# A diffusion trunk layer with expert retrieval: attention, value and gate products of two token tiles computed in a later stage

## The chip, the cores and the metric

The kernel runs on one core of one Trainium2 chip. The metric is device time in microseconds (us), the median over several executions of the same program; the kernel before has three. A profile is one further execution recorded by the hardware profiler, with a time of its own. TensorE has two clock levels, 1.2 and 2.4 GHz; the profile gives the granted clock of a stretch as a share of the higher one.

## What is computed

One layer for 384 tokens of width 1024: 128 context tokens (tile 0) and 256 latent tokens (tiles 1 and 2). Cut to what matters:

```python
h = rmsnorm(x, norm_attn) * (1.0 + sc_a) + sh_a
da_q, da_k, da_v, dn_q, dn_k, dn_v, dn_z, dn_b, dn_a = split(h @ w_in)
q, k = rope(da_q), rope(da_k)              # latent tokens only
o_da = diff_attention(q, [ctx_k, k], [ctx_v, v], lam)      # latent; context tokens see themselves
o_dn, s_f, s_b = deltanet_mixer(short_conv(dn_q, dn_k, dn_v), dn_z, ...)   # both directions
x = x + g_a * (concat(o_da, o_dn) @ w_out)
h = rmsnorm(x, norm_ffn) * (1.0 + sc_f) + sh_f
# PEER: 8 heads, 16 experts of 16384 for each token and head
eidx, gates = top_k over sums of two top_k(h @ w_pq @ sub_keys)
coef = gates * gelu(h . expert_u[eidx])
x = x + g_f * sum(coef * expert_v[eidx])
y = rmsnorm(x, norm_out)
```

Each token needs 128 rows of `expert_u` and 128 of `expert_v`, each of 1024 float32. Everything is float32.

## The kernel before, in words

Tokens are in three tiles of 128, one token per partition. One program serves five queues: TensorE (PE), VectorE (DVE), ScalarE (ACT), GpSimd (POOL) and the queue of SyncE (SP). The order of the work on PE, DVE, ACT and POOL is fixed ahead of time by a list scheduler in the file: `layer_steps` and its helpers name the steps with estimated lengths and what each comes after, and `place` puts the steps, by rank, into the first free time of their engines. `EARLIER` raises the rank of a few steps. Each engine then runs its own list strictly in order, and semaphores carry the dependences.

The steps that matter here:

- **Weight chunks.** Weights arrive as chunks of 128x4096 float32 (2048 KB) on SP's queue in the order of the list `CHUNKS`, into a ring `wring` of two places. A chunk is asked for when the chunk two before it has had its last use (`last_use`).
- **Tokens' products.** `token(c, t)` multiplies tile t with chunk c of the attention's query, key and value columns (c = 0, 1, 2) or with the gate z of the DeltaNet group (c = 3). Before, chunk c is loaded once and used for t = 0, 1, 2. `rope(t)` (on POOL) turns queries and keys of tiles 1 and 2, `da_turn(t)` transposes them, `score`, `a_turn` and `value` are the attention itself.
- **DeltaNet.** `channels`, `silu` and `c_turn` make the short convolution of all tiles, `gate_in` and `decay` its gates, `qk_turn` the transposes. The six (tile, direction) units run as three pairs (`PAIRS`): both directions of tile 0 first, then (1,0) with (2,1), then (2,0) with (1,1). A unit is `dn_scale`, `dn_decay`, `dn_scores`, seven levels of `dn_p` and `dn_t` that solve a triangular system, then `dn_w`, `dn_v`, `dn_o`, `dn_s`.
- **Output and choice.** For each tile `head_norm`, `z_gate`, `o_turn`, `w_out`, `resid`, `norm`, `x_turn`; then `query` (h @ w_pq) and `key_score` on PE and `top_key`, `pair_sums`, `top_pair`, `places`, `chosen`, `experts`, `slot_gates` on DVE choose the experts for four heads (half of the tile's 128 slots) at a time. `expert_rows` transposes the numbers for the second kind of row.
- **Rows.** POOL asks for the expert rows by indirect DMA, 128 rows (512 KB) at a time; such a request is called a row request below, and there are 768, numbered from 0 in the order of `GATHERS`: 64 of `expert_u` for the first half of tile 0 (`gu(0,0..63)`), 64 of `expert_v` (`gv`), 64 and 64 for the second half, then the same for tiles 1 and 2. A `gu` request is consumed by `dot` on DVE, four `gv` requests by one `v_batch` on PE, which needs the coefficients of its half (`coef`, after its 64 dots).
- **Homes of rows.** A request needs a free home of 4 KB per partition. There are 21: 0 to 11 in the buffer `big` (0 to 7 of them also hold the DeltaNet units' operands), 12 to 19 in `wring`, 20 in `hT`. `STAGES` says which homes a request may use by its number: requests 0 to 23 only homes 8 to 11; 24 to 127 homes 8 to 20; 128 to 159 homes 8 to 11 and 20; 160 to 223 also 4 to 7; from 224 on 0 to 11 and 20. While `wring` holds rows no weight chunk can be loaded.

Of the kernel before, what the change touches and what calls it, by code (L numbers as in the profile page):

```python
# [11 lines left out]
P = 128  # L12
# [47 lines left out]
STAGES = [(24, [8, 9, 10, 11]), (128, list(range(8, 21))), (160, [8, 9, 10, 11, 20]),  # L60
          (224, [4, 5, 6, 7, 8, 9, 10, 11, 20]), (2 * SLOTS * NT, list(range(12)) + [20])]
# [64 lines left out]
class Signal:  # L126
# [11 lines left out]
    def at(self, *key):  # L138
# [5 lines left out]
EARLIER = {("slot_gates", 1, 0): 50.0, ("value", 2, 3): 100.0, ("value", 1, 3): 100.0, ("x_turn", 1, 1): 100.0,  # L144
           ("slot_gates", 0, 0): 100.0, ("v_batch", 0, 0, 15): 100.0, ("slot_gates", 0, 1): 50.0}
# [149 lines left out]
def layer_steps(plan):  # L295
# [28 lines left out]
    for b in range(12):  # L324
# [9 lines left out]
    add(("decay",), ("PE", 0, 0.8, ("decay",), 3), [("ACT", 0, 1.0, ("decay",)), ("DVE", 0, 4.0, ("decay",))],  # L334
        after=[("gate_in",), ("c_turn", 11)])
    for t in range(NT):
        add(("qk_turn", t), ("PE", 0, 1.1, ("qk_turn", t), 2), ("ACT", 1.25), after=[("decay",)])
    for c in range(4):
        for t in range(NT):
            add(("token", c, t), ("PE", 0, 7.0, ("token", c, t), 1), ("ACT", 0.62),  # L340
                after=mixed + [("load", "da", c, 0) if c < 3 else ("load", "z", 0, 0),
                               ("@", 1, ("token", c, t - 1)) if t else None])
    add(("caches",), ("POOL", 0, 1.2, ("token", 2, 0)), after=[("token", 2, 0), ("token", 1, 0)])
    for t in (1, 2):
        add(("rope", t), ("POOL", 7.5), after=[("token", 0, t), ("token", 1, t), ("rope", t - 1) if t == 2 else None])
    for t in range(NT):
        add(("da_turn", t), ("PE", 0, 1.1, ("da_turn", t), 2), ("ACT", 1.25),
            after=[("rope", t) if t else ("token", 1, 0), ("token", 0, t)])
# [1804 lines left out]
```

## Time and profile before

| | |
|---|---|
| three runs, median | 1488.08 us (1482.41 to 1489.67) |
| profiled execution: time | 1485.91 us |
| its span, first to last instruction | 1483.8 us |
| busy: PE, DVE, POOL, ACT | 838.8, 800.3, 775.1, 263.9 us |
| moved by DMA | 491.30 MB, mean 331 GB/s |
| row requests (software queue) | 404.28 MB |
| weights and other loads on SP's queue | 85.62 MB |
| first row request asked for | 358.54 us |
| last row request asked for | 1464.12 us |

A busy time is the sum over the engine's instructions; it says nothing about which engine sets the end. The span is 2.1 us shorter than the execution's time, and all positions below are in us from the span's start.

### The profile page before, as it was taken

How to read it: one execution, taken by the hardware profiler on the slowest of the kernel's cores; microseconds unless marked ns; L12 is line 12 of the kernel's file. 1: busy time of each engine (PE TensorE's matmuls, PEld its weight loads, DVE VectorE, ACT ScalarE, POOL GpSimd, SP SyncE). 2: the span in 40 equal slices, each digit the busy share in tenths (PEclk: the TensorE clock that was granted, in tenths of full speed). 3: DMA queues.
4: the chain of work that ended last, by engine and by line, in shares of the span. 5: the costliest groups of instructions: out<-in, count | busy, mean ns of one | idle time of the engine just before them, and what ended most of it. 6: DMA issues, size and time to landing. Idle time of an engine off the chain costs nothing.

```text
span 1483.8 us, 14131 instructions
## 1 busy us (share of the span) xinstructions
PE 838.8 (57%) x4990; PEld 493.7 (33%) x4990; DVE 800.3 (54%) x1885; ACT 263.9 (18%) x615; POOL 775.1 (52%) x820
## 2 busy tenths in 40 slices
PE   5899999984296766668568015581154004510244
PEld 2565568674285326357215001181011001100010
DVE  1551312228798727774605896069983992069501
ACT  3243315331033322123101001100010001000000
POOL 0000600022577765644675667767677776777673
PEclk8999999997598999879769558896588557865587
DMA  9211325573897999999999999999999999999996
GB/s 351 108 63 78 128 80 205 226 292 136 302 409 295 373 401 345 346 367 364 336 410 418 410 410 409 409 414 410 409 409 405 409 409 409 409 409 410 408 395 271
DMA packets 120292, 491.30 MB, mean 331 GB/s; under 512 B 13344, under 2 KB 14240, under 8 KB 115360
## 3 DMA queue, kind: packets, MB, share of 16 engines
q0 software_dynamic: 111056, 404.28, 69.8%
q1 hardware_dynamic: 9024, 85.62, 14.7%
q8 instruction: 40, 0.66, 0.2%
q10 hardware_dynamic: 144, 0.52, 0.1%
q14 instruction: 28, 0.23, 0.0%
HBM read 487.74 MB, written 2.62 MB: 330 GB/s over the span
## 4 chain that ended last, share of the span: by engine, by line
DMA 30%; PE 27%; POOL 24%; issue 10%; DVE 8%; ACT 1%; SPq 0%; POOLq 0%; DVEq 0%; ACTq 0%
PE bank L1306 24%; POOL big L971 13%; DMA big<-in_eu,consts 12%; POOL big L960 6%; DMA big<-in_ev,rowT 4%; DMA big<-in_ev,idx 3%; DVE big L1999 3%; DMA big<-in_eu,idx 3%; DMA wring<-in_wch 3%; POOL wring L971 2%; PE bank L1421 2%; DMA hT<-in_ev,idx 1%; DMA hT<-in_eu,idx 1%; POOL hT L971 1%; PE bank L1312 1%
## 5 line engine op out<-in xcount | busy, mean ns | idle before, releaser
L1999 DVE CUSTOM_DVE_ANT_0 big<-big,hnow 128x1024 f32<-128x1024 f32 x326 | 395.5, 1220 | 221.4 <-DMA big<-in_eu,consts 185.1
L1306 PE MATMUL bank<-big,W 128*32 128x512 f32 x1256 | 237.7, 808 | 175.6 <-DMA big<-in_ev,rowT 88.7
L960 POOL DMA_INDIRECT big<-in_eu,consts x236 | 221.1, 937 | 93.4 <-DVE consts L1999 44.6
L971 POOL DMA_INDIRECT big<-in_ev,rowT x196 | 188.5, 962 | 97.7 <-issue 54.9
L1312 PE MATMUL bank<-consts 128*128 128x128 f32 x6 | 2.7, 442 | 292.9 <-DVE consts L2014 292.9
L1306 PE MATMUL bank<-hT,wring 128*128 128x128 f32 (+1 forms) x960 | 156.7, 326 | 11.5 <-DVE hT L1676 5.5
L1306 PEld LDWEIGHTS bank<-big,W 128*32 128x32 f32 x1256 | 50.9, 131 | 329.8 <-issue 313.2
L1306 PEld LDWEIGHTS bank<-hT,wring 128*128 128x128 f32 x960 | 127.9, 199 | 41.7 <-issue 11.6
L960 POOL DMA_INDIRECT big<-in_eu,idx x90 | 84.9, 943 | 107.1 <-DVE coef L1999 54.3
L971 POOL DMA_INDIRECT big<-in_ev,idx x118 | 110.7, 939 | 45.8 <-issue 32.9
L1306 PE MATMUL bank<-big 128*128 128x128 f32 x720 | 94.4, 279 | 14.3 <-DVE big L1797 12.7
L1312 PEld LDWEIGHTS bank<-consts 128*128 128x128 f32 x6 | 1.1, 176 | 296.8 <-DVE consts L2014 296.8
L1306 PEld LDWEIGHTS bank<-big 128*128 128x128 f32 x720 | 86.2, 192 | 22.9 <-DVE big L1797 15.5
L1306 PE MATMUL bank<-hT,W 128*32 128x512 f32 x124 | 82.8, 806 | 14.9 <-DMA big<-in_ev,rowT 8.5
L1306 PE MATMUL bank<-wring,hT 128*128 128x512 f32 x192 | 86.6, 608 | 0.7 <-DMA wring<-in_wch 0.7
L871 POOL TENSOR_TENSOR gate<-tok,consts 128x512 f32<-128x512 f32 x2 | 2.8, 1385 | 151.9 <-ACT tok L986 151.9
L1306 PE MATMUL bank<-wring,W 128*32 128x512 f32 x348 | 60.2, 734 | 20.7 <-DMA wring<-in_ev,rowT 6.8
L986 ACT ACTIVATE big<-bank 128x512 f32<-128x512 f32 x88 | 52.1, 596 | 80.9 <-PE bank L1306 79.9
L1797 DVE TENSOR_TENSOR big<-bank,masks 128x512 f32<-128x512 f32 x42 | 28.6, 688 | 59.0 <-PE bank L1421 59.0
L1306 PEld LDWEIGHTS bank<-wring,hT 128*128 128x128 f32 x192 | 36.9, 195 | 44.4 <-issue 43.2
L1999 DVE CUSTOM_DVE_ANT_0 hT<-hT,hnow 128x1024 f32<-128x1024 f32 x33 | 40.2, 1218 | 16.1 <-DMA hT<-in_eu,idx 10.3
L2025 DVE TENSOR_TENSOR sq<-bank,gate 128x512 f32<-128x512 f32 x6 | 4.1, 689 | 81.8 <-PE bank L1306 81.7
(269 smaller groups left out, 1259.7 us busy)
## 6 DMA issues: line engine op xcount, KB each, us to landing
wring<-in_wch SPq DMA_DIRECT2D x37, 2048.0 KB, 8.7
big<-in_eu,consts POOLq DMA_INDIRECT x236, 11.6
big<-in_ev,rowT POOLq DMA_INDIRECT x196, 7.4
big<-in_ev,idx POOLq DMA_INDIRECT x118, 9.1
xs<-in_x SPq DMA_DIRECT2D x1, 1536.0 KB, 7.0
skr<-in_subk SPq DMA_DIRECT2D x6, 256.0 KB, 6.9
out_y<-xs SPq DMA_DIRECT2D x3, 512.0 KB, 6.7
big<-in_eu,idx POOLq DMA_INDIRECT x90, 6.1
```

Of the source, the lines that this page charges most:

```text
L871: nc.gpsimd.tensor_tensor(tv[0], half(0), table(C_COS), ALU.mult)
L960: nc.gpsimd.indirect_dma_start(row(slot), None, eu, bass.IndirectOffsetOnAxis(ap=idx[t][:, n:n + 1], axis=0)).then_inc(rows_in[slot], 16)
L971: nc.gpsimd.indirect_dma_start(row(slot), None, ev, bass.IndirectOffsetOnAxis(ap=rowT[t][:, n:n + 1], axis=0)).then_inc(rows_in[slot], 16)
L986: nc.scalar.activation(out, ps(*job)[:, 0:n] if src is None else src, func, **kw).then_inc(*reads(sig, key, *job))
L1306: return nc.tensor.matmul(out, lhsT, rhs, start=first, stop=last)
L1312: ins = nc.tensor.transpose(b[:, i * P:(i + 1) * P], src[:, i * P:(i + 1) * P], ident)
L1421: ins = nc.tensor.matmul(b[:, s], l[:, s], ident if r is None else r[:, s], start=False, stop=True, skip_group_check=True)
L1797: V.tensor_tensor(heads(PM[pi][d]), heads(ps(*job)[:, :]), rep(level_mask(d, lv), 4), ALU.mult).then_inc(*reads(p_ready, (t, d, lv), *job))
L1999: V.tensor_tensor_reduce(row(slot), row(slot), hnow[:, :], 1.0, 0.0, ALU.mult, ALU.add, coef[t % 2][:, n:n + 1]).then_inc(dot_ready, 1)
L2025: ins = V.tensor_tensor(sq[:, :], acc[h][:, :], gate[:, v, s], ALU.mult)
```

## The change

The products of tiles 1 and 2 with chunks 0, 1, 2 and z leave the stage ahead of the first row request. Their four chunks are loaded a second time, after tile 0's last `pq` chunk and ahead of tile 1's `out` chunks, and only then `token(c, 1)` and `token(c, 2)` run. What hangs on them goes along: `rope` moves from POOL to DVE, in four pieces (tile, query or key); the transposed q and k of the DeltaNet units of tiles 1 and 2 now lie in `gate` instead of in `big`, so that `keep_qk` on POOL (which copied them out) is gone; the row homes in `wring` wait for the last of the deferred products; tile 0's and tile 1's choice get buffers of their own (`E`, `hT[:, 2]`, `gsm`), so that `hT` of tiles 1 and 2 stays whole until the deferred products have read it; attention of tile 1 comes after tile 0's second half has been chosen. `STAGES` and `EARLIER` have new numbers.

```diff
+DEFER = (0, 1, 2, 3)
+def token_chunk(c, t):
+    return ("da" if c < 3 else "z", c % 3, int(t > 0 and c in DEFER))
 CHUNKS = ([("mod", m, 0) for m in range(4)] + [("dn", i, 0) for i in range(3)] + [("da", c, 0) for c in range(3)]
...
           + [("out", 0, 0), ("out", 1, 0), ("mod", 10, 0), ("mod", 11, 0)] + [("pq", i, 0) for i in range(4)]
+          + [token_chunk(c, 1) for c in DEFER]
           + [(kind, i, t) for t in (1, 2) for kind, count in (("out", 2), ("pq", 4)) for i in range(count)])
...
-STAGES = [(24, [8, 9, 10, 11]), (128, list(range(8, 21))), (160, [8, 9, 10, 11, 20]),
-          (224, [4, 5, 6, 7, 8, 9, 10, 11, 20]), (2 * SLOTS * NT, list(range(12)) + [20])]
+STAGES = [(24, [8, 9, 10, 11]), (144, [8, 9, 10, 11, 12, 13, 14, 15, 16, 17, 18, 19, 20]), (152, [8, 9, 10, 11, 20]), (256, [4, 5, 6, 7, 8, 9, 10, 11, 20]), (768, [0, 1, 2, 3, 4, 5, 6, 7, 8, 9, 10, 11, 20])]
...
-        last_use.update({("z", 0, 0): ("tok", 3, 2)})
-        last_use.update({("da", c, 0): ("tok", c, 2) for c in range(3)})
+        last_use.update({token_chunk(c, t): ("tok", c, t) for c in range(4) for t in range(NT)})
...
                 elif slot >= ROWS:
                     pool.wait_ge(*product.at("pq", 3, 0))
                     pool.wait_ge(*product.at("h2", 0, 1))
+                    if slot < ROWS + 8:
+                        for c in DEFER:
+                            pool.wait_ge(*product.at("tok", c, 2))
...
-                    pool.wait_ge(*kept.at())
...
+            def rope(t, w):
+                dve.wait_ge(*tok_ready.at(w, t))
...
+                V.tensor_tensor(t0, hi, table(C_SIN), ALU.mult)
+                link(V.tensor_tensor(t1, lo, table(C_SIN), ALU.mult))
+                V.tensor_tensor(lo, lo, table(C_COS), ALU.mult)
+                link(V.tensor_tensor(hi, hi, table(C_COS), ALU.mult))
+                V.tensor_tensor(lo, lo, t0, ALU.subtract)
+                V.tensor_tensor(hi, hi, t1, ALU.add).then_inc(*roped.next(t, w))
```

The new numbers move other steps too. Three places show what the prediction speaks of.

On PE, from level 0 of tile 0's second unit on. A row `wring,hT 128x512 x8` is one `token` step, `ident` with the row behind it one `dn_p`, and the other rows of `big` are `dn_t`. Before:

```order
L1421 MATMUL bank<-consts,big 128x128 x4
L1312 MATMUL bank<-consts,big 128x128 x4
L1306 MATMUL bank<-wring,hT 128x512 x8
L1312 MATMUL bank<-consts,big 128x128 x4
L1306 MATMUL bank<-ident 128x512
L1421 MATMUL bank<-big 128x128 x4
L1306 MATMUL bank<-ident 128x512
L1421 MATMUL bank<-big 128x128 x4
L1306 MATMUL bank<-big 128x128 x8
L1306 MATMUL bank<-wring,hT 128x512 x8
L1306 MATMUL bank<-big 128x128 x8
```

After:

```order
L1412 MATMUL bank<-consts,big 128x128 x4
L1300 MATMUL bank<-consts,big 128x128 x4
L1294 MATMUL bank<-wring,hT 128x512 x8
L1300 MATMUL bank<-consts,big 128x128 x4
L1294 MATMUL bank<-ident 128x512
L1412 MATMUL bank<-big 128x128 x4
L1294 MATMUL bank<-ident 128x512
L1412 MATMUL bank<-big 128x128 x4
L1294 MATMUL bank<-big 128x128 x16
```

Before, `token(2,2)` and `token(3,2)` stand here; after, the first `wring,hT` row is `token(3,0)`, the last of tile 0's own, and the units' levels follow each other without such a step.

On PE, at tile 0's last queries (`hT,wring 128x128`) and behind them; `consts,hT` is `h_turn(0)`, `consts,E` is `expert_rows(0,0)`. Before:

```order
L1306 MATMUL bank<-hT,wring 128x128 x64
L1306 MATMUL bank<-consts,big 128x128 x8
L1306 MATMUL bank<-tok 128x128 x4
L1312 MATMUL bank<-consts,big 128x128 x4
L1306 MATMUL bank<-tok 128x128 x4
```

After:

```order
L1294 MATMUL bank<-hT,wring 128x128 x64
L1300 MATMUL bank<-consts,hT 128x128 x8
L1294 MATMUL bank<-wring,hT 128x512 x8
L1300 MATMUL bank<-consts,E 128x128
L1294 MATMUL bank<-wring,hT 128x512 x24
L1294 MATMUL bank<-consts,big 128x128 x4
L1294 MATMUL bank<-wring,hT 128x512 x32
```

Where PE went on to the second pair's decay and scores, it now runs eight `token` steps first.

On POOL, from the first row request on. After:

```order
L893 TENSOR_TENSOR big<-big,gate 128x512
L942 DMA big<-in_eu,idx 128x1024 x24
L890 COPY small<-big 128x4
L893 TENSOR_TENSOR big<-big,gate 128x512
L942 DMA wring<-in_eu,idx 128x1024 x8
L942 DMA hT<-in_eu,idx 128x1024
```

Before, the same 24 requests to `big` are followed at once by the first eight to `wring`; now a `dn_decay` stands between them, and the first one to `wring` (request 24) waits for all eight deferred products, with everything behind it on POOL.

## Rows read from the trace of the kernel before

**Rows 1.** Windows: busy us (and instructions) by engine, granted clock, DMA share, GB/s.

```profile
117.60:358.50 240.90, 226.14 (x1314) 157.19 (x1314) 73.13 (x225) 82.13 (x177) 35.09 (x33) 0.96 0.40 153
358.50:399.60 41.10, 2.24 (x9) 1.98 (x10) 26.84 (x50) 1.67 (x5) 22.61 (x24) 0.50 0.85 286
399.60:459.00 59.40, 55.40 (x443) 53.57 (x443) 56.32 (x99) 19.30 (x33) 42.59 (x46) 0.95 0.95 368
459.00:550.70 91.70, 61.94 (x402) 28.32 (x402) 56.65 (x204) 30.25 (x82) 68.49 (x72) 0.87 0.95 365
550.70:611.00 60.30, 38.34 (x280) 33.41 (x279) 44.03 (x78) 16.89 (x36) 29.97 (x32) 0.91 0.94 340
611.00:770.60 159.60, 112.25 (x665) 68.40 (x665) 82.38 (x223) 31.04 (x66) 91.00 (x96) 0.79 0.96 367
770.60:1473.00 702.40, 246.67 (x1519) 96.93 (x1519) 410.04 (x914) 43.41 (x106) 484.05 (x512) 0.70 1.02 407
```

**Rows 2.** The page's DMA queues: packets, MB, share of 16 engines.

```profile
q0 software_dynamic: 111056, 404.28, 69.8%
q1 hardware_dynamic: 9024, 85.62, 14.7%
```

**Rows 3.** Timeline of POOL: row requests 0 and 24.

```profile
358.54 1.04 POOL L960 DMA_INDIRECT big<-in_eu,idx  x1 [39.75 <-DVE params L1980]
...
399.69 0.94 POOL L960 DMA_INDIRECT wring<-in_eu,idx  x1 [0.30 <-issue]
```

**Rows 4.** The chain that ended last, around tile 0's choice: start, us, what.

```profile
331.17 0.88 DVE hT L1888 x4
...
358.04 0.24 DVE params L1980
```

**Rows 5.** Timeline of PE: two channel blocks, token steps, `da_turn`, two queries, two `dn_decay`.

```profile
98.98 10.49 PE L1306 MATMUL bank<-hT,wring 128*128 128x384 f32 x32
...
137.60 16.53 PE L1306 MATMUL bank<-wring,hT 128*128 128x512 f32 x32
...
211.97 7.03 PE L1306 MATMUL bank<-wring,hT 128*128 128x512 f32 x16
...
234.25 2.78 PE L1312 MATMUL bank<-consts,tok 128*128 128x128 f32 x24
...
313.46 16.15 PE L1306 MATMUL bank<-hT,wring 128*128 128x128 f32 x128 [0.58 <-ACT hT L1035]
...
346.73 1.95 PE L1306 MATMUL bank<-consts,big 128*128 128x128 f32 x16
```

**Rows 6.** Timeline of DVE: the last channel block's taps, first and last of `gate_in`.

```profile
110.55 2.59 DVE L1691 SCALAR_TENSOR_TENSOR big<-big,params 128x386 f32<-128x386 f32 x4
138.07 0.18 DVE L1703 TENSOR_SCALAR small<-small 128x24 f32<-128x24 f32 x1 [24.93 <-ACT small L986]
...
145.97 0.18 DVE L1714 SCALAR_TENSOR_TENSOR small<-small 128x24 f32<-128x24 f32 x1
```

**Rows 7.** DMA issues in 240:350: count, KB each, median us to landing.

```profile
wring<-in_wch SPq DMA_DIRECT2D x11, 2048.0 KB, 8.3
```

**Rows 8.** DMA issues in 540:770, the same columns.

```profile
wring<-in_wch SPq DMA_DIRECT2D x6, 2048.0 KB, 9.7
```

**Rows 9.** Timeline of POOL: row requests 64, 201 and 256.

```profile
459.02 0.98 POOL L971 DMA_INDIRECT wring<-in_ev,rowT  x1 [4.97 <-DVE rowT L1990]
...
693.77 0.93 POOL L971 DMA_INDIRECT big<-in_ev,rowT  x1 [15.31 <-PE bank L1306]
...
770.68 0.94 POOL L960 DMA_INDIRECT big<-in_eu,consts  x1 [0.31 <-issue]
```

**Rows 10.** Timeline of DVE: a product of two operands of 512 columns.

```profile
270.70 0.68 DVE L1857 TENSOR_TENSOR sq<-xo 128x512 f32<-128x512 f32 x1
```

**Rows 11.** Timeline of DVE: dot 63 of tile 0, then `coef(0,0)`.

```profile
472.23 1.22 DVE L1999 CUSTOM_DVE_ANT_0 wring<-wring,hnow 128x1024 f32<-128x1024 f32 x1
...
474.53 0.23 DVE L2014 TENSOR_TENSOR consts<-coef,params 128x128 f32<-128x128 f32 x1
```

More of the change, by code:

```diff
@@ L302, in layer_steps @@
         if back and back[0] != "mod":
-            after += {"dn": [("channels", 4 * back[1] + i) for i in range(4)], "da": [("token", back[1], t) for t in range(NT)],
-                      "z": [("token", 3, t) for t in range(NT)], "out": [("w_out", back[2], back[1])],
+            after += {"dn": [("channels", 4 * back[1] + i) for i in range(4)],
+                      "da": [("token", back[1], t) for t in range(NT) if token_chunk(back[1], t) == back],
+                      "z": [("token", 3, t) for t in range(NT) if token_chunk(3, t) == back], "out": [("w_out", back[2], back[1])],
                       "pq": [("query", back[1], back[2])]}[back[0]]
@@ L333, in layer_steps @@
         after=mixed + [("c_turn", 7)])
[L334 removed]
+    add(("decay",), ("PE", 0, 0.8, ("decay",), 3), [("ACT", 0, 1.0, ("decay",)), ("DVE", 0, 1.6, ("decay",))],
         after=[("gate_in",), ("c_turn", 11)])
+    for t in (1, 2):
+        add(("key_scale", t), ("DVE", 1.3), after=[("decay",)])
     for t in range(NT):
[L337 removed]
+        add(("qk_turn", t), ("PE", 0, 1.1, ("qk_turn", t), 2), ("ACT", 1.25),
+            after=[("key_scale", t) if t else ("decay",), ("resid", 0, 1) if t == 2 else None])
     for c in range(4):
@@ L356, in layer_steps @@
                 add(key, [("DVE", 0, 1.1), ("PE", 0.5, 0.5, key, 1)], ("ACT", 0.65),
-                    after=[("mod_turn", (5, 11)[w]), ("resid", 2 * v, 1) if w else ("rope", 2), before])
+                    after=[("mod_turn", (5, 11)[w]), ("resid", 2 * v, 1) if w else None, before]
+                    + ([(k, 2 - v, d) for k in ("dn_scores", "dn_qg") for d in range(2)] if w or v else []))
     delta_steps(add)
@@ L459, in choice_steps @@
                    ("key_score", 3, 0) if (i, t) == (1, 1) else None])
-        add(("top_key", i, t), ("DVE", 5.7), after=[("key_score", i, t), ("dn_done", 2, 0) if t else None,
-                                                    ("z_gate", 0) if t else None])
+        add(("top_key", i, t), ("DVE", 5.7), after=[("key_score", i, t), ("dn_done", 2, 0) if t == 2 else None,
+                                                    ("z_gate", 0) if t else None]
+                + [("token", c, u) for c in range(4) for u in (1, 2) if t == 1])
     for hh in range(2):
@@ L469, in choice_steps @@
             add(("chosen", t, hh, w), ("DVE", 3.8), after=[("places", t, hh)])
-        add(("experts", t, hh), ("DVE", 0.6), after=[("chosen", t, hh, 0), ("chosen", t, hh, 1)])
+        add(("experts", t, hh), ("DVE", 0.6), after=[("chosen", t, hh, 0), ("chosen", t, hh, 1)]
+            + [("dn_decay", u, d) for u in (1, 2) for d in range(2) if t])
         add(("slot_gates", t, hh), ("DVE", 0.6), after=[("experts", t, hh), ("slot_gates", t, 0) if hh else None,
@@ L486, in expert_steps @@
         elif slot >= ROWS:
-            after += [("query", 3, 0), ("h_turn", 0)]
+            after += [("query", 3, 0), ("h_turn", 0)] + [("token", c, 2) for c in DEFER if slot < ROWS + 8]
         elif slot < 8:
@@ L973, in v_rows @@
                                              ).then_inc(rows_in[slot], 16)
-            run("POOL", {"token": token, "rope": rope, "dn_scale": dn_scale, "dn_decay": dn_decay, "dn_w": dn_w, "keep_qk": keep_qk,
+            run("POOL", {"token": token, "dn_scale": dn_scale, "dn_decay": dn_decay, "dn_w": dn_w,
                  "first_states": first_states, "gu": u_rows, "gv": v_rows})
```

133 lines of the change are left out of this document (62 added, 71 removed).

## Prediction

> **What bounds the kernel now.** I first read the windows by stage [rows 1]. The reader should see two regimes. Up to the first row request PE sets the pace: it is busy for 226.1 of the 240.9 us between 117.6 and 358.5, while the DMA engines move 153 GB/s. From then on the DMA engines set it: from 770.6 to 1473.0 they run at a share of 1.02 and 407 GB/s, and PE, DVE and POOL all have idle time. Between the two lie 412 us (358.5 to 770.6) in which the rate is 286 to 368 GB/s. The queues [rows 2] say what that traffic is: 404.28 MB of row requests, 0.526 MB for each of 768. The windows from 358.5 to 1473.0 add up to 432.0 MB (each rate times its length), which at 407 GB/s would need 1061 us; the stretch lasts 1114.5. So the kernel is a stage of PE, then a DMA stage with 53 us of unfilled time, nearly all ahead of 770.6.
>
> The second reading is where requests start [rows 3]: request 0 at 358.54, after POOL had waited 39.75 us for DVE to finish tile 0's choice, and request 24, the first into `wring`, at 399.69. The third is the chain behind request 0 [rows 4]: DVE works without a gap from 331.17 to 358.28, and what released it is PE's two queries from 313.46 on [rows 5]. Ahead of these, PE's list is what the path consists of.
>
> The time is therefore the moment of the first requests, plus what the stages up to request 256 lose, plus a fully used DMA stage. The change touches the first two and adds bytes.
>
> **A: the first request.** Eight token steps leave the list ahead of it. One takes 7.03 us (16 matmuls); two that ran under a lower clock took 16.53 together [rows 5]. These two, `token(1,1)` and `token(0,2)`, are among the eight, so 6 x 7.0 + 16.5 = 58.5 us. Two of three `da_turn` go, 1.9 of 2.78 us, and two `gate` transposes, eight matmuls of 0.116 us (2.78 / 24), 0.9 us: 61.3 in all. One `dn_decay` comes in ahead of the first query: half of 1.95, 1.0 us [rows 5].
>
> Against that stands lost cover. Before, token steps lay under `gate_in`, which keeps DVE and ACT from 138.07 to 146.15 [rows 6]. After, only the last channel block and some transposes stand there, and DVE convolves that block behind `gate_in`. So 8.1 us, then the taps (3.0: four in 2.59 and a first one of about the same length), then `silu` on ACT (about 2), 13 us in sum, lie between `gate_in` on PE and the last `c_turn`; PE has one channel block (half of 10.49) and three short transposes in that time, about 7 us. I add 6 us of idle PE. Bounds: 0, if the scheduler's order fills it, and 18, if in the units' levels, which lose their token steps too, another 12 us are exposed. I stay at the low end for the levels: two units run interleaved, so that while DVE and ACT work on one PE has the other's products. From the first query to request 0 I keep the 45.1 us of before (313.46 to 358.54): the first half of the first choice starts earlier, but the second query, which ends it, does not. A = -61.3 + 1.0 + 6 = -54.3, request 0 at 304.2.
>
> **B: request 24.** Before, 24 requests through four homes took 41.2 us. After, request 24 waits for all eight deferred products. The first query starts at 259.2 (313.46 - 54.3); four queries take 32.3 us (16.15 for two), and the key scores, a `dn_scores` and `h_turn`, 28 matmuls of 0.116 us with a copy between, 4 more: PE is free at about 296. Eight token steps are 56 us. The second loads: the first two chunks are asked for when query places come free, ahead of the token steps; the third and fourth are asked for when the first and second have had their last use, and land 9.7 us later beside row requests (8.3 without them) [rows 7, 8], while PE has one step of 7.0 in hand: 2.7 us of waiting each, 5.4. With a `dn_decay` between: 296 + 56 + 5.4 + 1.0 = 358.4, against 399.69. So -41.3 at request 24, and B = +13.0. It can't be much less: by 358 the engines have to move 24 requests and the last two chunks, 16.8 MB, 41 us at 407 GB/s after 304.2. That is the lower bound (B = 0); the upper is 20, if the fourth chunk lands only 9.7 us after the third.
>
> Bytes: four chunks of 2048 KB are 8.4 MB, or 20.6 us at 407 GB/s. I cost them at nothing beyond the 5.4 us, since they fall into a stage that leaves room: in 304 to 358 the engines can move 22 MB and need at most 21. Landing 1.4 us later beside row requests shows that both kinds share the engines. The Trainium skill (Trainium Kernel Development and Optimization, section Key Constraints) says that DMAs issued from SP and from POOL run on the same 16 engines and interleave. By that rule the second loads are never free where the engines are full, and the sum would be poorer by the whole 20.6 us; it is a rival below.
>
> **C: requests 24 to 256.** Before, 371 us. Four places change. Request 64 waited 4.97 us for DVE's copy of the row numbers, which stood behind dot 56 [rows 9]; it now stands ahead of dot 0: -5. `coef(0,0)` came right behind dot 63 (473.45 to 474.53) [rows 11]; now the scaling, decay and scores of the third pair stand between, with a round trip over PE and ACT: about 10 us, of which half was paid before between dots: +5. Requests 128 to 159 had five homes and took 60.3 us, 1.88 each, against 1.43 to 1.49 in the two stages before [rows 1]; now only 8 requests have five: 24 x 0.43 = -10, bounded by 0, since two chunk loads (10 us) fall there too; I take -7. Requests 160 to 255 took 159.6 us with one wait of 15.31 for the `v_batch` that frees homes [rows 9]; tile 1's output and query now come some 17 dots later, attention of tile 2 stands behind them, and homes 0 to 3 open later: 0 to +20, taken at +5, since PE has 47 us idle there. `rope` on DVE is 24 products of 256 columns, half of 0.68 us each [rows 10], 8 us; three of its four pieces stand where DVE waits for request 24 anyway. If that cover were gone they cost 6. C = -2, from -15 to +25.
>
> **D: from request 256 on** homes and order are as before, and the engines are full; at 770.68 POOL waited for nothing [rows 9]. 0.
>
> Sum: -54.3 + 13.0 - 2 = -43.3. The profiled execution took 1485.9 (span 1483.8 and 2.1 around it), which is 2.2 below the median of the three runs, 1488.1, and inside their range. Prediction: **1443 us**. Check by bytes: 440.4 MB after 304.2 at 407 GB/s would end at 1386; I say 1430, so 44 us stay unfilled, against 53 before. The floor with nothing unfilled is 1386 + 12.9 (1473.0 to the execution's end) = 1399.
>
> **Rivals.**
>
> *Given back downstream.* Three ways. The second loads come wholly on top: -43.3 + 20.6, 1463; for it speaks a share of 0.85 to 0.96 in all stages from 358.5 to 770.6, against it that request 24 waits for PE and not for bytes. Or PE's 61 us, moved into the stretch with the waits, end half on the chain: 1473; but PE was busy for 270 of 412 us there, so 142 were free. Or the levels of tile 0's units don't shrink by their four token steps (28 us), because DVE and ACT round trips set them: 1471; against it, DVE is busy for 73 of 241 us there.
>
> *Slower: the clock.* While PE was idle, 2.24 us busy in 41.1, its granted clock was 0.50, the level of 1.2 GHz; with 94% busy it was 0.96 [rows 1]. If the deferred steps, with their waits for chunks, ran at the lower level, one takes 14 us, request 24 comes at 296 + 112 + 1 = 409 and the time is 1485.9 + 9.6 - 2 = 1493. It decides from 12.2 us a step on (then request 24 stands at its old place). Against it: the steps follow queries, and no gap among them is longer than a landing. The Trainium skill (TensorE: Matmul & The Clock Gate, section Part 1: The HAM clock gate) calls the slow clock the default, which activity releases. By that rule steps that stand back to back run at 2.4 GHz, as I assume.
>
> *More.* The unfilled 53 us shrink further, as the second half's numbers are ready earlier: 1399 to 1425.
>
> **Chances.** The forecast (1425 to 1458) 0.60; given back downstream (1458 to 1480) 0.18: loads 0.07, levels 0.06, PE 0.05; more 0.10; the clock 0.12, half of it in a milder form that ends within 0.5% of before and half above. What a measurement of this kernel can tell from no change is about 0.5% (7 us). Faster 0.88, same 0.06, slower 0.06. The range 1418 to 1470 leaves out the slow half of the second case, the clock, and the far end of the fourth: 0.2.
>
> **What would show it.** A: request 0 at 298 to 316, PE busy above 85% from the last channel block to the queries. B: the eight steps at about 7 us each, PE waiting twice for a chunk, POOL's one long wait at the first request into `wring`, some 10 us, released by ACT or PE; request 24 near 358. C: no wait for row numbers at request 64; requests 128 to 159 in some 50 us; request 256 near 727. D: 512 requests in 702 us. Wrong it would be by a clock of 0.5 under the deferred steps, by request 0 after 325 with PE idle in the levels, or by request 201 waiting over 30 us.

## The result, and the profile after

The changed kernel takes 1450.97 us (median of 9 executions, 1448.41 to 1459.24), the kernel before 1486.92 on the same chips (10 executions): ratio 0.9775, 95% interval 0.9751 to 0.9798. That is 36 us faster where 43 were forecast, inside the range. The profiled execution took 1448.0 us, with a span of 1445.8.

The windows by stage come first, with the same columns and cut at the same row requests as [rows 1] (0, 24, 64, 128, 160 and 256).

```profile
117.60:301.30 183.70, 170.73 (x1138) 126.19 (x1138) 75.86 (x227) 64.63 (x139) 19.93 (x21) 0.99 0.63 236
301.30:357.00 55.70, 52.04 (x131) 23.96 (x130) 32.56 (x60) 7.27 (x12) 24.33 (x26) 0.97 0.84 302
357.00:411.00 54.00, 46.33 (x371) 44.41 (x370) 52.38 (x98) 17.75 (x30) 40.15 (x43) 0.94 0.97 369
411.00:509.70 98.70, 64.41 (x452) 35.42 (x451) 60.72 (x194) 22.01 (x51) 67.68 (x72) 0.86 0.85 328
509.70:570.50 60.80, 47.27 (x319) 39.73 (x318) 43.14 (x81) 19.06 (x45) 30.20 (x32) 0.86 0.93 355
570.50:730.50 160.00, 107.20 (x650) 64.41 (x653) 87.34 (x242) 40.88 (x96) 90.89 (x97) 0.86 0.97 378
730.50:1433.00 702.50, 251.41 (x1535) 99.98 (x1527) 409.73 (x914) 42.25 (x104) 482.25 (x512) 0.70 1.02 406
```

The PE stage is 57 us shorter (183.7 for 240.9), still with PE busy 93% of it. In the second stage PE now works for 52.0 of 55.7 us at a granted clock of 0.97, where it had 2.2 of 41.1 at 0.50 [rows 1]. The last stage is the same to 0.1 us, with 406 GB/s for 407. The one that got longer besides the second is requests 64 to 128, 98.7 us for 91.7, at a lower DMA share.

The page's DMA queues answer to [rows 2]:

```profile
q0 software_dynamic: 111056, 404.28, 71.4%
q1 hardware_dynamic: 9600, 94.01, 16.8%
```

The row requests are the same; SP's queue moves 8.39 MB more, the four second loads.

The timeline of POOL shows row requests 0, 12, 24, 64, 77, 128, 160, 201, 256 and 767, and ahead of 77 four products of the DeltaNet's third pair:

```profile
301.33 1.04 POOL L942 DMA_INDIRECT big<-in_eu,idx  x1 [38.77 <-PE bank L1294]
...
329.93 0.94 POOL L942 DMA_INDIRECT big<-in_eu,idx  x1 [9.15 <-DVE coef L2013]
...
357.09 1.00 POOL L942 DMA_INDIRECT wring<-in_eu,idx  x1 [3.46 <-PE bank L1294]
...
410.99 0.94 POOL L953 DMA_INDIRECT wring<-in_ev,rowT  x1 [0.30 <-issue]
...
429.39 1.05 POOL L877 TENSOR_TENSOR big<-dn_tok,small 128x512 f32<-128x512 f32 x1
430.39 1.04 POOL L879 TENSOR_TENSOR big<-dn_tok,small 128x512 f32<-128x512 f32 x1
431.39 1.04 POOL L877 TENSOR_TENSOR big<-dn_tok,small 128x512 f32<-128x512 f32 x1
432.38 1.03 POOL L879 TENSOR_TENSOR big<-dn_tok,small 128x512 f32<-128x512 f32 x1
...
446.04 1.00 POOL L953 DMA_INDIRECT wring<-in_ev,rowT  x1 [8.22 <-PE bank L1294]
...
509.75 0.94 POOL L942 DMA_INDIRECT wring<-in_eu,idx  x1 [0.30 <-issue]
...
570.55 0.94 POOL L942 DMA_INDIRECT big<-in_eu,idx  x1 [0.30 <-issue]
...
645.85 0.93 POOL L953 DMA_INDIRECT big<-in_ev,rowT  x1 [14.46 <-PE bank L1294]
...
730.50 0.94 POOL L942 DMA_INDIRECT big<-in_eu,consts  x1 [0.31 <-issue]
...
1424.17 0.94 POOL L953 DMA_INDIRECT big<-in_ev,idx  x1 [0.30 <-issue]
```

The 38 us of span come from these starts. Request 0 is 57.2 us earlier than in [rows 3], request 24 42.6, request 256 40.2 ([rows 9]), request 767 39.9; the stretch from there to the end is 21.6 us for 19.7. Request 64 no longer waits (4.97 in [rows 9]). Request 77 is the new wait: it starts 35.0 us after request 64 (22.2 before) and 17.6 after request 76 (7.0 before); in these 17.6 us POOL works on the pair's steps for some 8 and is idle for 8.2.

The timeline of PE answers to [rows 5]: the deferred token steps, first one, then three, then four.

```profile
294.17 7.13 PE L1294 MATMUL bank<-wring,hT 128*128 128x512 f32 x16 [0.36 <-DMA wring<-in_wch]
301.14 0.27 PE L1300 MATMUL bank<-consts,E 128*128 128x128 f32 x1
301.35 20.87 PE L1294 MATMUL bank<-wring,hT 128*128 128x512 f32 x48
...
326.77 29.43 PE L1294 MATMUL bank<-wring,hT 128*128 128x512 f32 x64 [3.66 <-DMA wring<-in_wch]
```

They run at some 7 us each, PE waits once for a chunk, and the last is done at 356.2, 0.9 us ahead of request 24. What stands between dot 63 and `coef(0,0)` shows in the timeline of DVE:

```profile
426.41 1.21 DVE L2013 CUSTOM_DVE_ANT_0 wring<-wring,hnow 128x1024 f32<-128x1024 f32 x1
...
427.89 0.68 DVE L1768 TENSOR_TENSOR big<-rowT,small 128x512 f32<-128x512 bf16 x1
...
428.82 5.15 DVE L1768 TENSOR_TENSOR big<-rowT,small 128x512 f32<-128x512 bf16 x1
...
436.32 0.16 DVE L1781 TENSOR_TENSOR small<-bank,small 128x4 f32<-128x4 f32 x1 [1.24 <-PE bank L1294]
...
440.24 0.23 DVE L2028 TENSOR_TENSOR consts<-coef,params 128x128 f32<-128x128 f32 x1
```

In [rows 11] the product of the coefficients came 2.3 us after the start of dot 63; now it comes 13.8 after it. The second L1768 row is the same operation as the first and takes 5.15 us instead of 0.68, over the four POOL rows above.

### The profile page after: what moved, and what is told of

Its sections match the earlier page's. It is cut to its first block, busy times and chain, and to the rows that moved or that the text cites. A ratio compares the mean times of both kernels' runs of the same rounds, so it can differ in the third digit from the quotient of the medians.

```text
span 1445.8 us, 14182 instructions
## 1 busy us (share of the span) xinstructions
PE 837.8 (58%) x4990; PEld 492.4 (34%) x4990; DVE 811.3 (56%) x1909; ACT 263.8 (18%) x615; POOL 756.7 (52%) x806
## 3 DMA queue, kind: packets, MB, share of 16 engines
q1 hardware_dynamic: 9600, 94.01, 16.8%
## 4 chain that ended last, share of the span: by engine, by line
DMA 29%; POOL 18%; PE 10%; issue 8%; DVE 4%; ACT 1%; POOLq 0%; DVEq 0%; ACTq 0%
DMA big<-in_eu,consts 11%; PE bank L1294 10%; POOL big L953 8%; DMA big<-in_ev,rowT 8%; POOL big L942 7%; DMA big<-in_ev,idx 7%; DVE big L2013 2%; POOL wring L953 2%; DMA hT<-in_ev,rowT 2%; DMA big<-in_eu,idx 2%; POOL hT L953 1%; DMA wring<-in_eu,idx 1%; POOL hT L942 1%; DVE big L1811 0%; ACT E L1160 0%
## 5 line engine op out<-in xcount | busy, mean ns | idle before, releaser
L2013 DVE CUSTOM_DVE_ANT_0 big<-big,hnow 128x1024 f32<-128x1024 f32 x318 | 386.0, 1220 | 209.4 <-DMA big<-in_eu,consts 170.7
L1294 PE MATMUL bank<-big,W 128*32 128x512 f32 x1256 | 233.9, 801 | 179.4 <-DMA big<-in_ev,rowT 89.4
L1294 PE MATMUL bank<-hT,wring 128*128 128x128 f32 (+1 forms) x960 | 160.5, 331 | 12.6 <-DVE hT L1668 5.7
L942 POOL DMA_INDIRECT big<-in_eu,idx x82 | 77.4, 944 | 97.9 <-DVE coef L2013 45.9
L1294 PE MATMUL bank<-big 128*128 128x128 f32 x720 | 99.3, 288 | 13.8 <-DVE big L1811 9.7
L1294 PEld LDWEIGHTS bank<-big 128*128 128x128 f32 x720 | 90.4, 200 | 22.6 <-DVE big L1811 12.0
L877 POOL TENSOR_TENSOR big<-dn_tok,small 128x512 f32<-128x512 f32 x6 | 7.2, 1208 | 131.7 <-DVE small L1713 131.6
L1294 PE MATMUL bank<-wring,W 128*32 128x512 f32 x348 | 57.4, 715 | 23.1 <-DMA wring<-in_ev,rowT 13.9
L953 POOL DMA_INDIRECT wring<-in_ev,rowT x39 | 36.7, 941 | 20.5 <-issue 10.4
```

What stands on the lines that cost most here:

```text
L877: nc.gpsimd.tensor_tensor(heads(VB[pi][d]), v4, col(beta[:, t, c4], P), ALU.mult).then_inc(*dn_pool.next("vb", t, d))
L942: nc.gpsimd.indirect_dma_start(row(slot), None, eu, bass.IndirectOffsetOnAxis(ap=idx[t][:, n:n + 1], axis=0)).then_inc(rows_in[slot], 16)
L953: nc.gpsimd.indirect_dma_start(row(slot), None, ev, bass.IndirectOffsetOnAxis(ap=rowT[t][:, n:n + 1], axis=0)).then_inc(rows_in[slot], 16)
L1294: return nc.tensor.matmul(out, lhsT, rhs, start=first, stop=last)
L2013: V.tensor_tensor_reduce(row(slot), row(slot), hnow[:, :], 1.0, 0.0, ALU.mult, ALU.add, coef[t % 2][:, n:n + 1]).then_inc(dot_ready, 1)
```

## Experiments

Each is the changed kernel with the edit shown. Ratios are to the kernel before on the same chip (changed kernel: 0.9775); positions are of one profiled execution each.

| kernel | request 0 | 24 | 128 | 256 | median us | ratio, 95% interval |
|---|---|---|---|---|---|---|
| before | 358.5 | 399.7 | 550.7 | 770.7 | 1486.92 | 1 |
| changed | 301.3 | 357.1 | 509.7 | 730.5 | 1450.97 | 0.9775 (0.9751 to 0.9798) |
| e_nodefer | 358.3 | 398.5 | 548.8 | 772.4 | 1488.22 | 1.0032 (1.0019 to 1.0045) |
| e_z | 340.4 | 381.7 | 530.3 | 758.0 | 1471.45 | 0.9901 (0.9866 to 0.9936) |
| e_two | 337.1 | 378.2 | 525.6 | 751.3 | 1462.96 | 0.9834 (0.9797 to 0.9871) |
| e_three | 321.6 | 368.9 | 518.4 | 743.8 | 1460.16 | 0.9846 (0.9821 to 0.9870) |
| e_shortload | 305.1 | 354.4 | 505.6 | 729.4 | 1445.77 | 0.9738 (0.9714 to 0.9762) |
| e_shorttok | 307.5 | 358.4 | 514.8 | 736.2 | 1455.83 | 0.9811 (0.9793 to 0.9829) |
| e_shortboth | 305.7 | 349.0 | 504.9 | 730.6 | 1446.63 | 0.9746 (0.9723 to 0.9770) |
| e_split1 | 305.1 | 355.6 | 511.8 | 734.8 | 1451.86 | 0.9778 (0.9760 to 0.9795) |
| e_stages | 304.6 | 359.1 | 517.7 | 741.7 | 1459.94 | 0.9834 (0.9814 to 0.9854) |
| e_c77 | 308.1 | 361.5 | 513.3 | 737.2 | 1452.66 | 0.9779 (0.9747 to 0.9810) |
| e_c77p | 305.8 | 362.3 | 515.7 | 741.3 | 1456.52 | 0.9803 (0.9782 to 0.9824) |
| e_v201 | 306.6 | 362.3 | 514.3 | 742.7 | 1457.58 | 0.9804 (0.9775 to 0.9834) |

**How much is deferred.** Four kernels, from no chunk to three.

e_nodefer:

```diff
-DEFER = (0, 1, 2, 3)
+DEFER = ()
```

> The changed kernel with no token step deferred and no chunk loaded twice; its other edits (rope on VectorE, tile 1's own buffers, the new stages of homes, the new order numbers) stay. Theory, that the deferral alone carries the gain: all twelve token steps stand ahead of the first request again, request 0 comes at 345 to 360 us (301 with the deferral, 359 in the kernel before), and the time is 1475 to 1492 us, that of the kernel before. Rival, that the freed buffers and the rope moved off GpSimd carry half of it or more: request 0 before 335 us and 1455 to 1470 us.

Measured 1.0032: without the deferral the other edits gain nothing. Request 0 is back at 358.3. The timeline of POOL in e_nodefer, at requests 0 and 64:

```profile
358.29 1.02 POOL L942 DMA_INDIRECT big<-in_eu,idx  x1 [38.77 <-DVE params L1994]
...
467.32 0.98 POOL L953 DMA_INDIRECT wring<-in_ev,rowT  x1 [11.61 <-DVE rowT L2004]
```

Here the planner puts the row numbers late, and request 64 waits for them; yet request 128 comes 150.3 us after request 24, against 151.0 before.

e_z:

```diff
-DEFER = (0, 1, 2, 3)
+DEFER = (3,)
```

> The changed kernel with only the gate chunk deferred: two of the eight token steps (14 us of TensorE) and one of the four second loads. Theory, that each deferred step is worth its TensorE time ahead of request 0, less what it gives back ahead of request 24: request 0 12 to 18 us earlier than without any deferral, the time 8 to 14 us below it. Rival, that the attention chunks are what counts, since they hold the ring that the gate's modulation chunks come through: nothing, within 4 us of the kernel without deferral. Second rival, that any deferral frees the whole wait: within 8 us of the full deferral (1451 us).

The time fell 16.8 us below e_nodefer, more than the 8 to 14 expected, and request 0 by 17.9. Request 24 came 41.3 us after it, as without deferral: the windows of e_z show PE idle for most of that stretch and its clock at 0.65.

```profile
340.40:381.70 41.30, 12.02 (x53) 7.84 (x51) 26.34 (x46) 3.70 (x6) 22.76 (x25) 0.65 0.84 280
```

e_two:

```diff
-DEFER = (0, 1, 2, 3)
+DEFER = (2, 3)
```

> The changed kernel with two chunks deferred instead of four (the third attention chunk and the gate chunk): four token steps, 28 us of TensorE, and two second loads. What e_z showed: its two deferred steps did not hold request 24, which came 41 us after request 0 as without any deferral, since 24 rows take that long through the four homes they have. Theory now: deferred steps are free until they fill those 41 us. Then request 0 comes near 322 to 330 us, request 24 again some 41 us later (363 to 371), and the time is 1458 to 1466 us. Rival, by the terms of the prediction (what stands ahead of request 24 on TensorE is given back step for step): request 24 later than 45 us after request 0 and no better than e_z, 1468 to 1474.

Time (1463) and distance of request 24 (41.0 us) came as expected by the theory, request 0 did not: 337.1, only 3.3 us before e_z. So the time doesn't confirm the theory: as much again (3.2 us) was won between requests 24 and 256, of which the theory says nothing. Steps that leave do not each bring their own length at request 0.

e_three (with `expert_rows(0,0)` put behind the first deferred step on PE and ahead of the dots on DVE):

```diff
-DEFER = (0, 1, 2, 3)
+DEFER = (1, 2, 3)
...
+    move(row["PE"], [("expert_rows", 0, 0)], ("token", 1, 2))
+    move(row["DVE"], [("expert_rows", 0, 0)], ("rope", 1, 1))
```

> The changed kernel with three chunks deferred (the second and third attention chunk and the gate chunk), and the row numbers of tile 0 kept ahead of the rows as with four: six token steps, 42 us of TensorE, three second loads. Theory, that the 41 us of the first 24 rows through four homes hide that much and no more: request 0 near 310 to 318 us, request 24 at 352 to 359, the same as with four chunks (357), and the time 1446 to 1455, within 5 us of four. Rival, that each chunk is worth the same: 6 to 12 us slower than four chunks, 1457 to 1463.

The theory fell in its number: request 24 came at 368.9, 47.3 us after request 0, and the time is 1460.2, in the rival's range. PE's six steps were not the reason, since POOL had no wait for PE ahead of request 24; the rows themselves went slower through their four homes (request 12 came 25.0 us after request 0, 20.1 before), as the next kernels show for four chunks. The rival's reason, that each chunk is worth the same, isn't shown either: two chunks and three can't be told apart (0.9834 and 0.9846). With four the kernel is faster (0.9775), clear of three and at the edge of what can be told from two.

**What request 24 waits for.** e_shortload:

```diff
-                sp.dma_start(wring[:, n % WSLOTS], wch[src]).then_inc(chunk_in[n % WSLOTS], 16)
+                part = 1 if name[2] == 1 and name[0] in ("da", "z") else KD
+                sp.dma_start(wring[:, n % WSLOTS, 0:part], wch[src, :, 0:part]).then_inc(chunk_in[n % WSLOTS], 16)
```

> The changed kernel with its four second loads cut to one eighth (256 KB instead of 2 MB each), so that the deferred steps of tiles 1 and 2 multiply by whatever else the ring's home held: the weights' reload is left out. Theory, that the loads lie beside TensorE's token steps and cost only the 3.7 us wait for the third of them: that wait goes, request 24 comes 3 to 6 us earlier, and the time falls by 3 to 6 us. Rival, that the transfers set the end and every byte counts: 7.3 MB fewer at about 406 GB/s, 18 us faster, near 1433 us.

0.9738 for 0.9775 is some 5 us less, with intervals that overlap; 18 us would be 0.965, outside of both. The loads cost a wait, not their bytes. PE's wait for a chunk is gone; windows of e_shortload from request 0 to 24:

```profile
305.10:354.40 49.30, 49.30 (x129) 22.87 (x128) 34.39 (x65) 6.79 (x11) 24.29 (x27) 1.00 0.80 266
```

e_shorttok:

```diff
-                for k in range(KD):
+                ks = (0, KD - 1) if t and c in DEFER else range(KD)
+                for k in ks:
```

> The changed kernel with two of eight partial products in each deferred token step (the other six are left out of tiles 1 and 2): 8 x 7.03 us of TensorE become about 8 x 1.8 us; all loads stay. Theory, that TensorE's steps set request 24: it then waits for the second pair of chunks, which can be asked for as soon as the first pair is used up (about 305 us) and lands some 11 us later, so request 24 comes near 325 to 338 us instead of 357 and the time falls by 12 to 28 us. Rival, that request 24 is held as long by the loads or by VectorE's dot products: request 24 after 350 us and a time within 5 us of the changed kernel.

The theory fell and the rival held: with the eight steps at 23.0 us of PE instead of 57.4, request 24 still came 50.9 us after request 0 (55.8 in the changed kernel), and the time did not fall (0.9811). Timeline of PE in e_shorttok, three of the eight steps:

```profile
300.25 1.98 PE L1294 MATMUL bank<-wring,hT 128*128 128x512 f32 x4 [0.24 <-DMA wring<-in_wch]
...
323.75 3.78 PE L1294 MATMUL bank<-wring,hT 128*128 128x512 f32 x4 [8.05 <-DMA wring<-in_wch]
...
353.29 3.75 PE L1294 MATMUL bank<-wring,hT 128*128 128x512 f32 x4 [17.08 <-DVE big L1786]
```

The last step waits 17.08 us for a bank that DVE gives back with `dn_decay(2,1)`, and that stands behind dot 17 on DVE's list. So a second path was almost as long as PE's: rows through four homes, dots, bank. In the changed kernel it shows at request 12, which waits 9.15 us for a dot and comes 28.6 us after request 0, 21.7 in e_shortload; that dot itself had waited 8.86 us for its rows (timeline of DVE in the changed kernel):

```profile
328.43 1.22 DVE L2013 CUSTOM_DVE_ANT_0 big<-big,hnow 128x1024 f32<-128x1024 f32 x1 [8.86 <-DMA big<-in_eu,idx]
```

The clock fell too: behind the long waits four matmuls took 3.75 us, where those of the first step took 1.98 and sixteen take 7.03 at the full clock [rows 5].

e_shortboth (both edits):

> The changed kernel with both cuts together: second loads of 256 KB, and two of eight partial products in each deferred token step (the rest left out). Theory after the first runs: request 24 waits for the later of two things that run side by side, TensorE's 61 us behind the first request and the 24 rows on their way through four homes, which take 41 us alone and about 50 while 2 MB loads pass them. Then with both cut request 24 comes 40 to 45 us after request 0 (54 to 56 in the changed kernel, 51 with the steps alone cut, 49 with the loads alone cut) and the time is 1436 to 1445 us. Rival, that the low TensorE clock that the cut steps leave behind (0.60 in that stage) costs as much as the earlier request gains: request 24 as early, but the time 1446 to 1456.

Request 24 came 43.3 us after request 0, as the theory has it, so the stage is the later of two: PE's steps, which begin 7.2 us ahead of request 0 and are done 54.9 behind it in the changed kernel, and the rows' way of 41 alone or about 50 beside the loads. The time is the rival's (1446.6): from request 24 to 128 it took 155.9 us instead of 152.7, and 225.7 instead of 220.8 from there to 256. That the clock was the reason isn't shown: from request 24 to 64 it is 0.91, for 0.94 in the changed kernel, and e_split1, the next kernel, takes as long there (57.3 us for 53.9) at 0.94.

e_split1:

```diff
-                    if slot < ROWS + 8:
-                        for c in DEFER:
+                    for c in DEFER:
+                        if CHUNK_NO[token_chunk(c, 2)] % WSLOTS == (slot - ROWS) // 4:
                             pool.wait_ge(*product.at("tok", c, 2))
```

> The changed kernel with one wait split in two: a row that goes to a home in one half of the ring waits for the token steps of the two chunks that lay in that half, not for all four. Homes 12 to 15 (requests 24 to 27) then wait for the second attention chunk and the gate chunk, whose last step is done 7 us before the last of all. Theory, that TensorE's last token step is what request 24 waits for at the end, by 3.5 us of GpSimd's idle time ahead of it: request 24 comes 51 to 53 us after request 0 instead of 54 to 56, and the time falls by 2 to 4 us, to 1447 to 1449. Rival, that requests 28 and on wait for the last step all the same: within 1.5 us.

Request 24 came 50.5 us after request 0, and the wait ahead of it is gone; the timeline of POOL in e_split1:

```profile
354.22 1.27 POOL L893 TENSOR_TENSOR big<-big,gate 128x512 f32<-128x512 f32 x1
355.64 1.00 POOL L942 DMA_INDIRECT wring<-in_eu,idx  x1
```

The time is that of the changed kernel (0.9778), as the rival has it. Of the 5.3 us that request 24 came nearer to request 0, 3.4 were given back by request 64: DVE, with its dots and three pieces of `rope`, is busy 54.8 of the 57.3 us between, and POOL now waits for its dots.

**Requests 64 to 256.** e_stages:

```diff
-STAGES = [(24, [8, 9, 10, 11]), (144, [8, 9, 10, 11, 12, 13, 14, 15, 16, 17, 18, 19, 20]), (152, [8, 9, 10, 11, 20]), (256, [4, 5, 6, 7, 8, 9, 10, 11, 20]), (768, [0, 1, 2, 3, 4, 5, 6, 7, 8, 9, 10, 11, 20])]
+STAGES = [(24, [8, 9, 10, 11]), (128, list(range(8, 21))), (160, [8, 9, 10, 11, 20]),
+          (224, [4, 5, 6, 7, 8, 9, 10, 11, 20]), (2 * SLOTS * NT, list(range(12)) + [20])]
```

> The changed kernel with the old stages of homes (128, 160, 224 in place of 144, 152, 256). Theory, that the waits in that stretch stand on VectorE's dot products and the delta rule's steps among them, whatever homes there are: 218 to 226 us from request 128 to request 256 (220.8), and a time within 4 us of the changed kernel, 1447 to 1455. Rival, by the prediction's term for this stretch: the old numbers cost 7 us there, 1456 to 1462.

In the time the rival was right: 0.9834 for 0.9775, some 9 us slower. In the stretch that both name, requests 128 to 256, it took 224.0 us for 220.8, inside the theory's range; request 128's own wait lies ahead of it, and requests 160 to 256 took 3.7 us less. In e_stages the five homes now make the first requests of that stage wait for `v_batch` (timeline of POOL, requests 128 and 129), and requests 128 to 160 take 67.6 us, 6.8 more than with the new numbers:

```profile
517.71 0.94 POOL L943 DMA_INDIRECT hT<-in_eu,idx  x1 [5.85 <-PE bank L1295]
522.25 0.93 POOL L943 DMA_INDIRECT big<-in_eu,idx  x1 [3.60 <-PE bank L1295]
```

e_c77 (`move` takes steps out of an engine's list and puts them ahead of another):

```diff
+    move(row["DVE"], [("dn_scale", 2, 0), ("dn_scale", 1, 1)], ("dot", 0, 58))
+    move(row["DVE"], [("dn_decay", 2, 0), ("dn_decay", 1, 1)], ("dot", 0, 63))
+    move(row["DVE"], [("coef", 0, 0)], ("dn_scores", 2, 0))
```

> The changed kernel with VectorE's order moved at one place: the third pair's two scale steps go ahead of dot product 58 and its two decay steps ahead of dot product 63, and the coefficients of tile 0's first half come right behind dot product 63, ahead of the third pair's scores. Theory, that request 77 waits 17.6 us because the coefficients stand behind some 12 us of VectorE's delta-rule work: the wait falls by 4 to 8 us, request 256 comes as much earlier, and the time falls by 4 to 8 us. Rival, that the DMA engines set the end of that stage anyway and the time returns at later waits: request 77 earlier, request 256 and the time within 2 us.

Request 77 came 10.7 us after request 76 instead of 17.6 (POOL idle 2.7 us instead of 8.2), but requests 71 and 76 waited longer, and it came 33.1 us after request 64 (35.0); the time is the same, as the rival has it. The stall met another operation: the coefficients' own product, timeline of DVE in e_c77, while POOL's four products ran from 439.30 to 443.3.

```profile
439.21 4.27 DVE L2040 TENSOR_TENSOR consts<-coef,params 128x128 f32<-128x128 f32 x1 [0.31 <-ACT coef L1253]
```

e_c77p (e_c77, and):

```diff
+    move(row["POOL"], [("dn_scale", 1, 1), ("dn_scale", 2, 0), ("dn_decay", 2, 0), ("dn_decay", 1, 1)], ("gv", 0, 0, 6, 1))
```

> The kernel e_c77 (coefficients of tile 0's first half right behind dot product 63) with GpSimd's order moved too: its scale and decay steps of the third pair stand 12 v-row requests later, ahead of request 89 instead of request 77. In the changed kernel and in e_c77 one short VectorE operation on the way to the coefficients took 5.15 and 4.27 us instead of 0.68 and 0.23, each time over the same stretch as GpSimd's four products of 1.04 us. Theory one, that these four products hold VectorE back: no operation between dot product 63 and the coefficients takes over 1.5 us, request 77 waits under 8 us (17.6 in the changed kernel, 10.7 in e_c77) and comes 26 to 30 us after request 64 (35.0 and 33.1). Theory two, that the stretch from request 24 to request 128 is set by the delta rule's chain on TensorE and VectorE, so that a wait removed at request 77 returns at later requests: 148 to 154 us from request 24 to 128 as before (152.7 and 151.8), and a time within 4 us of the changed kernel, 1447 to 1455. Its rival, that the rows are what sets it: the stretch 6 to 9 us shorter and 1442 to 1446 us.

Timeline of DVE in e_c77p: the product at its normal length, and a tile of the second choice caught instead, under POOL's products at 459.08 to 463.1.

```profile
438.35 0.29 DVE L2041 TENSOR_TENSOR consts<-coef,params 128x128 f32<-128x128 f32 x1 [0.31 <-ACT coef L1254]
...
458.50 4.70 DVE L1972 SCALAR_TENSOR_TENSOR E<-E 128x64 f32<-128x64 f32 x1
```

Theory one held: request 77 came 29.1 us after request 64. Theory two held in the stretch, 153.4 us from request 24 to 128, because POOL's 7 us of pair steps, which had lain in the wait of request 77, now stand bare ahead of request 89 (8.2 us); in the time it missed its upper end by 1.5 us. So this stretch says nothing on the theory's reason, the delta rule's chain: what was taken out at request 77 came back as POOL's own work.

e_v201:

```diff
+    for e in ("DVE", "ACT"):
+        move(row[e], [("coef", 0, 1)], ("expo", 2, 0))
+    move(row["ACT"], [("fill", 0, 1, 0)], ("expo", 2, 0))
+    move(row["PE"], [("coef", 0, 1), ("v_batch", 0, 1, 0)], ("gate", 1, 0, 1))
+    move(row["PE"], [("v_batch", 0, 1, 1)], ("query", 1, 1))
```

> The changed kernel with the coefficients of tile 0's second half ahead of tile 2's first soft-max on VectorE and ScalarE, and with their TensorE part and the first v batch ahead of the gate product and the second query. Theory, that request 201 waits 15.4 us for VectorE and ScalarE steps (some 4 us) and for a query's product in front of the first v batch (8 us): its wait falls by 6 to 10 us, and the time falls by 4 to 10 us. Rival, that rows in flight hide the wait or the next v batches take it over: the time within 2 us.

Request 201 came 6.9 us after request 200 instead of 15.4. But the second batch, now ahead of the query, waits on PE for rows that are still under way, and the query holds up the third. Timelines of PE and of POOL (requests 205 and 209) in e_v201:

```profile
654.92 3.64 PE L1308 MATMUL bank<-big,W 128*32 128x512 f32 x16 [7.30 <-DMA big<-in_ev,rowT]
658.49 8.05 PE L1308 MATMUL bank<-hT,wring 128*128 128x128 f32 x64
```

```profile
658.85 0.94 POOL L967 DMA_INDIRECT big<-in_ev,rowT  x1 [7.75 <-PE bank L1308]
...
672.83 0.94 POOL L967 DMA_INDIRECT big<-in_ev,rowT  x1 [9.31 <-PE bank L1308]
```

From request 201 to 256 it took 96.3 us instead of 84.6: in this profile more was lost than gained. The time (0.9804) can't be told from 0.9775. None of these orders beats the changed kernel by more than the intervals can tell.

## Why the prediction was right, by its steps

In the profiled execution the steps add up to -57.2 (A), +14.6 (B), +2.4 (C), +0.3 (D) and +1.9 at the end: -38.0 us of span, for -43.3 forecast.

**A was right in its sum.** Forecast: request 0 at 304.2. Measured 301.3, and in nine executions of kernels with the same order up to there 301.3 to 308.1, middle 305.7. PE was busy 93%. e_nodefer shows that nothing but the deferral brings it. Part of the agreement is luck, since two terms were off in opposite directions. Windows from the span's start to request 0, before and after:

```profile
0.00:358.50 358.50, 320.38 (x1666) 210.80 (x1666) 118.46 (x312) 121.10 (x289) 36.37 (x38) 0.95 0.43 164
...
0.00:301.30 301.30, 265.81 (x1531) 183.81 (x1531) 119.82 (x316) 114.38 (x276) 21.21 (x26) 0.96 0.55 208
```

PE's busy time fell by 54.6 us, where I had 60.3, and its idle time by 2.6 (38.1 to 35.5), where I had added 6. The half-shrunk levels, a rival at 1471, did not come.

**B was right in size, and half right in its reason.** Forecast +13.0, request 24 at 358.4; measured +14.6, 357.1. PE's steps end it, by 3.5 us of POOL's time, but with one wait for a chunk (3.66 us) instead of two of 2.7, and not behind a POOL that has long been idle: I had 10 us of wait there. The rows through four homes, which I left at 41 us, took 50 beside the loads. With PE's steps cut short it still came 50.9 us after request 0 (e_shorttok), so that shorter steps alone could have given 5 us.

**The loads** cost some 5 us by e_shortload, where I had 5.4; the intervals overlap. Where PE's steps are cut too they cost some 9 (0.9811 in e_shorttok, 0.9746 in e_shortboth), since the rows' way then ends the stage. The rival that put their 20.6 us wholly on top did not come: the stage had room.

**C is the step that was off**, -2 forecast and +2.4 measured in the profiled execution. Request 64: -5 forecast, -5.4 measured (request 24 to 64). Request 77: +5 forecast, +12.8 measured, of which 5.8 came back by request 128. I had priced `coef(0,0)`'s new place by DVE's and PE's steps, some 10 us with half of it paid before; the 5.15 us of a stalled operation was in no row that I used. Requests 128 to 159: -7 forecast, +0.4 measured. With the deferral the new numbers of `STAGES` are worth that much (6.8 us there in e_stages, some 9 in the time); what I missed is that with the old ones the deferral makes this stage 7.2 us longer (67.6 for 60.4). Without the deferral they shorten nothing: e_nodefer has them too and takes 60.1. The step that failed is the price by the request, 24 x 0.43. In the changed kernel 16 requests go out back to back, and then those that still have five homes wait for the dots that give homes back, 21.5 us in sum at requests 144, 148, 149 and 151; the first and the last of these in the timeline of POOL:

```profile
536.03 0.94 POOL L942 DMA_INDIRECT hT<-in_eu,idx  x1 [6.71 <-DVE coef L2013]
...
559.37 0.94 POOL L942 DMA_INDIRECT big<-in_eu,idx  x1 [7.22 <-DVE coef L2013]
```

Requests 160 to 255: +5 forecast, +0.4 measured.

What sets requests 24 to 128 stayed open in part. In ten of the kernels in the table that stretch lasted between 147 and 154 us, whichever wait was taken out of it, and 156 to 159 in the other four. From request 24 to 64 of the changed kernel DVE is all but full (busy 52.4 of 54.0 us), with a DMA share of 0.97. From 64 to 128 no engine is full (POOL, the busiest, 67.7 of 98.7) and the DMA share is 0.85; the delta rule's chain was my theory for it, and it was argued, not shown.

**D was right**: 693.7 us from request 256 to 767, 693.4 before. The end of the program took 2 us more.

**The slower rival** did not come: 0.97 under the deferred steps. (In its sum 409 is 9.3 and not 9.6 behind request 24's old place; 1493 stands.) It was near in another way: in e_shorttok, where the steps are short and wait, the clock of that stage fell to 0.60.

## What to carry to other kernels

Where a kernel ends with a fully used stage of transfers, as here, work ahead of its first transfer can be worth moving behind it, even at the price of loading its weights twice (36 us gained for 8.4 MB), if the stage that takes it in has room on its engine and on the DMA engines. Before pricing such a move, look for the second path that is almost as long as the one you shorten, as the rows through four homes were beside PE's steps. A wait of a queue can be the cover of that queue's own work: taken out at request 77, it only laid bare what POOL had done in it.

## What the runs showed of the hardware

Three times POOL's run of four products held a short DVE operation for as long as the run lasted: 5.15 us instead of 0.68 (after), 4.27 instead of 0.23 (e_c77), and in e_c77p 4.70, where the next operation of the same form took 0.21. When the run was moved, the hold moved with it. It is not always so: at the first pair of the changed kernel the same products and the same DVE operation took turns, and both were longer, 1.52 us instead of 0.68 on DVE and 1.48 instead of 1.04 on POOL. Timelines of DVE and of POOL:

```profile
137.48 1.52 DVE L1768 TENSOR_TENSOR big<-rowT,small 128x512 f32<-128x512 bf16 x1
```

```profile
138.42 1.48 POOL L879 TENSOR_TENSOR big<-dn_tok,small 128x512 f32<-128x512 f32 x1
```

What decides between the two isn't shown. The Trainium skill (SBUF — State Buffer, section Who interferes with whom) says that a VectorE instruction with two SBUF inputs contends with a GpSimd instruction that reads SBUF, and calls the port pair that they share an exclusive lock. The traces agree that one of the two stops, in these three cases for all four instructions of the run (4.0 us).

The granted clock of the stage from request 0 to 24 differed with what PE did there: 0.97 with PE busy 93% of it, 1.00, the level of 2.4 GHz, without a gap (e_shortload), 0.65 when PE was busy 29% of it (e_z), and 0.60 with the short steps and the long waits between them, though PE was busy 46% of it. At 0.60 and 0.65 a part of the stage ran at the lower level, 1.2 GHz. Windows of e_shorttok:

```profile
307.50:358.40 50.90, 23.26 (x44) 10.56 (x45) 29.34 (x55) 6.68 (x11) 24.27 (x26) 0.60 0.88 320
```

In nine executions of kernels with the same order up to request 0, that request came anywhere from 301.3 to 308.1 us, so that a difference of a few us at one place of one profile means little.
